# One matmul job per weight tile, and a stage input loaded in four pieces

## The edit

The matmuls of one output block were one operation that named all the weight tiles of the job as read. Now each tile's eight row blocks are an operation of their own, which names its own tile. The order of the matmuls is the same. In stage 4 the load of the 8 MB activation `mT` is cut into four loads with names of their own, and each operation there names the quarter that it reads.

```diff
-                rkeys = [t[1] for t in tiles] + list(job.get("keys", ()))
+                gk = job.get("gkeys")
+
+                def jkeys(g, job=job, gk=gk):
+                    return [gk[g]] if gk is not None else list(job.get("keys", ()))
...
-                        def mm(e, tiles=tiles, cbi=cbi, banks=banks, nk=nk, actT=actT, tok0=tok0, nhalf=nhalf):
-                            for kt in range(nk):
-                                tv = tiles[kt // 8][0]
...
-                        S.add("tensor", mm, reads=rkeys, writes=["pb%d" % b_ for b_ in banks])
+                        for g in range(nk // 8):
+                            def mm(e, tiles=tiles, cbi=cbi, banks=banks, nk=nk, actT=actT, tok0=tok0, nhalf=nhalf, g=g):
+                                tv = tiles[g][0]
+                                for kt in range(g * 8, g * 8 + 8):
...
+                            S.add("tensor", mm, reads=[tiles[g][1]] + jkeys(g), writes=["pb%d" % b_ for b_ in banks])
                         job["ep"](cbi, banks)
...
-                        S.add("tensor", mm, reads=rkeys, writes=["pb%d" % bk])
+                        for g in range(nk // 8):
+                            def mm(e, tiles=tiles, tb=tb, bk=bk, nk=nk, actT=actT, g=g):
+                                tv = tiles[g][0]
+                                for kt in range(g * 8, g * 8 + 8):
...
+                            S.add("tensor", mm, reads=[tiles[g][1]] + jkeys(g), writes=["pb%d" % bk])
                         job["ep"](tb, bk)
...
-            S.dma("sync", mT, mT_d.rearrange("(kt p) t -> p kt t", p=128), writes=["mT"])
+            for g in range(4):
+                S.dma("sync", mT[:, g * 8:(g + 1) * 8, :], mT_d[g * 1024:(g + 1) * 1024, :].rearrange("(kt p) t -> p kt t", p=128),
+                      writes=["mT%d" % g])
...
-            run_jobs(jobs_T2(w_out, 0, D, mT, ["mT"], list(range(8)), make_ep_resid(xw[3072:4096, :], x1_d)))
+            j4 = jobs_T2(w_out, 0, D, mT, [], list(range(8)), make_ep_resid(xw[3072:4096, :], x1_d))
+            for j_ in j4:
+                j_["gkeys"] = ["mT%d" % g for g in range(4)]
+            run_jobs(j4)
```

More of the change, by code:

```diff
@@ L392, in run_jobs @@
                         banks = next_banks(nhalf)
-                        def mm(e, tiles=tiles, cbi=cbi, banks=banks, nk=nk, actT=actT, tok0=tok0, nhalf=nhalf):
-                            for kt in range(nk):
-                                tv = tiles[kt // 8][0]
[L397 to L401, removed]
-                        S.add("tensor", mm, reads=rkeys, writes=["pb%d" % b_ for b_ in banks])
+                        for g in range(nk // 8):
+                            def mm(e, tiles=tiles, cbi=cbi, banks=banks, nk=nk, actT=actT, tok0=tok0, nhalf=nhalf, g=g):
+                                tv = tiles[g][0]
+                                for kt in range(g * 8, g * 8 + 8):
+                                    for hf in range(nhalf):
+                                        ins = e.matmul(PB[banks[hf]][:, :], lhsT=tv[:, kt % 8, cbi * 128:(cbi + 1) * 128],
+                                                       rhs=actT[:, kt, tok0 + hf * 512: tok0 + (hf + 1) * 512],
+                                                       start=(kt == 0), stop=(kt == nk - 1))
+                                return ins
+                            S.add("tensor", mm, reads=[tiles[g][1]] + jkeys(g), writes=["pb%d" % b_ for b_ in banks])
                         job["ep"](cbi, banks)
@@ L406, in run_jobs @@
                         bk = next_banks(1)[0]
[L408 to L413, removed]
-                        S.add("tensor", mm, reads=rkeys, writes=["pb%d" % bk])
+                        for g in range(nk // 8):
+                            def mm(e, tiles=tiles, tb=tb, bk=bk, nk=nk, actT=actT, g=g):
+                                tv = tiles[g][0]
+                                for kt in range(g * 8, g * 8 + 8):
+                                    ins = e.matmul(PB[bk][:, :], lhsT=actT[:, kt, tb * 128:(tb + 1) * 128], rhs=tv[:, kt % 8, :],
+                                                   start=(kt == 0), stop=(kt == nk - 1))
+                                return ins
+                            S.add("tensor", mm, reads=[tiles[g][1]] + jkeys(g), writes=["pb%d" % bk])
                         job["ep"](tb, bk)
```

## The computation

```python
h = rms_norm(x, g_mix[l])
proj = jnp.einsum('bsd,de->bse', h, w_in[l])          # 4096 x 20496
qa, ka, va, qb, kb, vb, f_logit, gate_a, gate_b = jnp.split(proj, split_at, axis=-1)
...
o_a = chunked_relpos_attention(heads_a(qa), heads_a(ka), heads_a(va), rel_bias[l])
o_b = forgetting_attention(heads_b(qb), heads_b(kb), heads_b(vb), log_f)
u_a = jnp.einsum('bse,ed->bsd', o_a, w_branch_a[l])
u_b = jnp.einsum('bse,ed->bsd', o_b, w_branch_b[l])
merged = (jax.nn.sigmoid(gate_a + b_gate[l, :D_MODEL]) * u_a
          + jax.nn.sigmoid(gate_b + b_gate[l, D_MODEL:]) * u_b)
x = x + jnp.einsum('bsd,de->bse', merged, w_out[l])   # 4096 x 4096
h2 = rms_norm(x, g_ffn[l])
hidden = jax.nn.silu(jnp.einsum('bsd,df->bsf', h2, w_gate_ffn[l])) * \
    jnp.einsum('bsd,df->bsf', h2, w_up_ffn[l])        # 4096 x 11008
x = x + jnp.einsum('bsf,fd->bsd', hidden, w_down_ffn[l])
...
return rms_norm(x, g_final)
```

## Where the time went without the edit

| | |
|---|---|
| time before, median of 2 runs | 10916.12 us (10613.11 and 11219.12) |
| the profiled execution's own time | 10604.75 us |
| its span on the slowest core (core 3) | 10603.2 us |
| spans of the 8 cores | 10541.7 to 10603.2 us |
| PE busy | 9766.2 us, 92% |
| ACT, DVE, POOL busy | 1391.3, 1055.3, 767.5 us |
| matmuls | 44544, of them 24832 on L398 and 7680 on L411 |
| mean granted TensorE clock, core 3 | 0.960 |

### Its profile

One profiled execution on the slowest core, in us unless ns is written; L12 is line 12 of the kernel. 1 busy time (PEld: TensorE's weight loads), 2 busy tenths in 40 slices (PEclk: granted clock), 3 DMA queues, 4 the chain that ended last, 5 costly groups with the idle time before them and its releaser, 6 DMA issues.

```text
span 10603.2 us, 106914 instructions; the slowest of 8 cores (10541.7 to 10603.2 us)
## 1 busy us (share of the span) xinstructions
PE 9766.2 (92%) x44544; PEld 4286.1 (40%) x44544; DVE 1055.3 (10%) x988; ACT 1391.3 (13%) x2240; POOL 767.5 (7%) x792
## 2 busy tenths in 40 slices
PE   5989897899999999579999979699999999999995
PEld 3444443444444444222222434344444444444442
DVE  1010100100000000351111110200000000000001
ACT  2020200200000001245554000100000000000000
POOL 0000000000000000110000210000000000000000
PEclk8989898999999999789999989899999999999997
DMA  9696969965555556441112577645544455498888
GB/s 175 111 168 108 172 95 143 167 102 97 90 93 99 99 97 98 83 95 37 37 37 47 119 148 147 166 75 90 90 86 82 83 90 90 71 201 182 176 169 231
DMA packets 991674, 1205.25 MB, mean 114 GB/s; under 512 B 122528, under 2 KB 841408, under 8 KB 978288
## 3 DMA queue, kind: packets, MB, share of 16 engines
q0 software_dynamic: 712192, 726.36, 46.9%
q1 hardware_dynamic: 279008, 472.06, 14.5%
HBM read 1771.41 MB, written 153.22 MB: 182 GB/s over the span
## 4 chain that ended last, share of the span: by engine, by line
PE 87%; DMA 6%; DVE 3%; another core or an unknown queue 1%; issue 1%; SPq 1%; POOL 1%; ACT 0%; DVEq 0%; POOLq 0%; ACTq 0%
PE pb L398 49%; PE pb L411 15%; PE pb L831 10%; PE pb L606 3%; PE pb L675 3%; PE pb L614 2%; PE pb L607 2%; DMA RW<-w_in 2%; DVE RS L341 1%; PE pb L351 1%; SPq L86 1%; DMA out<-RS 1%; PE pb L505 1%; DMA RS<-x_d 1%
## 5 line engine op out<-in xcount | busy, mean ns | idle before, releaser
L398 PE MATMUL pb<-RA,RW 128*128 128x512 bf16 x24832 | 5378.1, 380 | 98.7 <-DMA RW<-w_g 34.7
L398 PEld LDWEIGHTS pb<-RA,RW 128*128 128x128 bf16 x24832 | 2433.0, 98 | 3042.4 <-issue 124.6
L411 PE MATMUL pb<-RW,RA 128*128 128x512 bf16 x7680 | 1695.5, 384 | 150.3 <-DMA RW<-w_in 74.2
L411 PEld LDWEIGHTS pb<-RW,RA 128*128 128x128 bf16 x7680 | 758.3, 99 | 1077.8 <-issue 197.7
L620 ACT ACTIVATE RW<-pb 128x512 bf16<-128x512 f32 x1216 | 720.0, 597 | 763.1 <-PE pb L675 394.0
L614 PE MATMUL pb<-RW 128*128 128x512 bf16 x1216 | 468.1, 385 | 161.1 <-DVE RS L639 81.2
L86 POOL DMA_DIRECT2D RW<-w_in x352 | 308.6, 896 | 3931.1 <-PE pb L398 2460.9
L831 PE MATMUL pb<-RW 128*128 128x512 bf16 x2624 | 570.4, 380 | 5.3 <-DMA RW<-hid_d 5.3
L606 PE MATMUL pb<-RW 128*128 128x512 bf16 x1216 | 470.2, 387 | 8.4 <-DVE RA L632 6.2
L831 PE MATMUL pb<-RW,RA 128*128 128x512 bf16 x2048 | 445.6, 380 | 25.3 <-DMA RW<-w_d 25.3
L442 DVE CAST RS<-pb 128x512 bf16<-128x512 f32 x176 | 121.6, 692 | 3486.8 <-PE pb L411 2227.7
(11 more groups left out here) (77 smaller groups left out, 2417.9 us busy)
## 6 DMA issues: line engine op xcount, KB each, us to landing
RW<-w_in POOLq DMA_DIRECT2D x352, 1024.0 KB, 23.7
RW<-w_g POOLq DMA_DIRECT2D x84, 1024.0 KB, 16.5
RW<-w_u POOLq DMA_DIRECT2D x84, 1024.0 KB, 17.9
RW<-w_d POOLq DMA_DIRECT2D x80, 1024.0 KB, 14.2
RW<-hid_d SPq DMA_DIRECT2D x40, 2048.0 KB
RS<-xw SPq DMA_DIRECT2D x32, 2048.0 KB
RW<-w_out POOLq DMA_DIRECT2D x32, 1024.0 KB, 23.5
x_d<-RS SPq DMA_DIRECT2D x128, 256.0 KB
```

Source lines behind the costliest of these rows:

```text
L398: ins = e.matmul(PB[banks[hf]][:, :], lhsT=tv[:, kt % 8, cbi * 128:(cbi + 1) * 128], rhs=actT[:, kt, tok0 + hf * 512: tok0 + (hf + 1) * 51 ...
L411: ins = e.matmul(PB[bk][:, :], lhsT=actT[:, kt, tb * 128:(tb + 1) * 128], rhs=tv[:, kt % 8, :], start=(kt == 0), stop=(kt == nk - 1))
```

## A guess before measuring

It took TensorE, busy 92% of the span, as the bound. About 25 us from single waits plus 10 us from six w_in waits made 35 us off 10613.11 us: 10,578 us, between 10,515 and 10,640.

## Measured

Run time went down by 0.77%.

The kernel after takes 0.9923 of the time of the kernel before (95% interval 0.9899 to 0.9947): 0.77% less, or 82 us of 10613.11 us, between 56 and 107 us by the interval. The times after were 10521.59 to 10530.83 us, and those of the kernel before beside them 10588.01 to 10640.51 us. The spans of the two profiled executions differ by 72.7 us in the mean over cores, so the true gain may lie somewhat under 82 us. The time lies inside the forecast's range, but the gain is more than twice the forecast 35 us by either figure.

A forecast was written before the change was run, and what follows sets the result against it.

The forecast's parts named there:

- the six waits for w_in: Third chunk and after: transfers are the limit, so only one block's matmuls and slightly earlier ring tiles count, 10 us.
- The head of the last block: Input projection: matmuls on a block's earlier tiles move into the wait, 24 of 32, at most about 5.4 us.
- a few microseconds for the other two: Third chunk and after: a little for ring tiles given back earlier, within the 10 us for six w_in waits.
- 5 and 4 us: Single waits: 5 us for the kernel's first wait for w_in, 4 us for the wait for w_ba.
- the wait for w_out: Single wait for w_out: a block's matmuls on earlier tiles move into it, 5 us, or 7 at 0.24 us each.
- w_g: Single wait for w_g: a block's matmuls on earlier tiles move into it, 11 us.
- w_ba: Single wait for w_ba: a block's matmuls on earlier tiles move into it, 4 us.
- one block's head: At each wait, only the matmuls on one block's earlier tiles move into it: at most about 5.4, 10.9 or 3.6 us.
- The cut of stage 4's load: Stage 4's load of mT: cutting it moves as many bytes as before, so nothing was counted.
- The strongest way to a slower kernel: Some 1,900 new boundaries each break the matmul stream for 0.15 us: 285 us, 10,900 us; doubted. Over 2% slower: 0.03.

## Looking back

### Why the prediction came out within its range, and its gain too small

**The main cause.** The gain is 0.77%, 82 us (56 to 107), and its largest single part comes from one place, the third chunk of the input projection. There eight short jobs of 28 us of matmuls follow four long ones, and each has 4 MB of weights to load. From the first long job to the forget-logit matmuls these twelve jobs took 504.0 us before and 475.6 us after. With the change in these twelve jobs alone they took 472.1 us, and with the change everywhere else but there 503.6 us. A second kernel with the change in them, different only in stage 4, took 469.3 us, so the stretch gives 28 to 35 us. Before, a job gave its four ring tiles back only when its last matmul was done, so the loads for the next job but one began late, and the DMA engines stood still for 19 us (mean over cores) between 1560 and 1800 us. After, they stood still for 0.2 us, and the stream of loads that bounds the stretch began earlier, by the earlier give-back of the last long job.

**The step that failed.** The forecast counted 10 us for the six waits for w_in "in the third chunk and after it", because they "stand in a stretch where the transfers are the limit" and "there the same data set the end". (On core 3 four of the six, 66.7 us in all, are in the third chunk; one of 9.2 us is in the fourth and one of 1.1 us in the second.) On that core the third chunk alone gave 38.8 us. The parts are read from the two timelines: the first load that a short job waited for was asked for 15.8 us earlier (1544.31 and not 1560.08), of which 3.9 us were gained before the chunk, which leaves 11.8. From that issue to the last tile of the last short job it took 245.84 us and not 267.78, 21.9 us less; this core had 21 us of pauses before and none after. The head of the last block gave 30.18 - 25.10 = 5.1 us. The forecast had the last of these right and left a few microseconds for the other two. Without its pauses the stream of loads took as long before as after (267.78 - 21 = 247 us, and 245.84). So transfers did limit the stretch, but not without a pause: a load waited for a ring tile, the tile for the end of a job, and the job for its load. In such a loop a microsecond cut can count once per turn, until the pauses are gone. In the mean over cores the stretch gave 28.4 us, so this term was at least 18 us too small, a little under half of the 38 to 47 us by which the forecast was short. Most of the rest is the lead of 10.6 us before the chunk and the 14.8 us between the fourth chunk and stage 3, where the forecast had 5 and 4 us.

**That the limit was near is what the halves show.** The change has two halves: TensorE starts on a tile as soon as that tile is there (the early start), and it gives a tile back with the last matmul that reads it (the early give-back). With the early start alone the stretch took 485.1 us on cores 0 to 3, where it took 510.6 before and 478.2 after. With the early give-back alone it took 480.6 us on all cores, where it took 504.0 before and 475.6 after. Each alone closed most of the pauses (6 and 2.4 us were left of 19), and their gains do not add up. With the change in the eight short jobs alone, the last long job gave back late as before, and the stretch took 486.4 us on cores 4 to 7, where it took 497.4 before and 473.0 after. That is about as long as with the early start alone, where that job gives back late too.

**The starts of the stages were right.** The forecast gave 5 to 7 us for the wait for w_out, 11 for w_g and 4 for w_ba. From the issue of w_out's first load to the first epilogue of stage 4 it took 65.3 us before and 60.5 after, 4.8 us less. From stage 5's first transpose to the down projection, with the wait for w_g in it, the lead grew by 11.6 us. Both come from the early start: with the early give-back alone the first took 66.1 us and the lead did not grow in the second. On core 3 the wait for w_ba fell from 24.8 to 18.5 us, with 16 matmuls done inside it. That the first output block needs its last tile before the second may begin is seen in full at the start of stage 4: three pieces of eight matmuls, and then the wait for the fourth tile. Inside the wait a piece took up to 3.57 us, 0.45 us for a matmul at a granted clock of 0.50 (twice the usual time), and that cost nothing, since the tile was not there yet. From the last tile to the first epilogue it took 9.2 us before (6324.04 to 6333.20) and 3.7 us after (6265.57 to 6269.3), 5.4 us less, as the forecast had it for one block's head.

**The cut of stage 4's load was right.** It was forecast to bring nothing. With the load in one piece again the kernel took 10517.75 us in one execution, against 10521.59 to 10530.83 with four, and the start of stage 4 59.9 us against 60.5. The Trainium skill (DMA: Bandwidth & Descriptors, Measured (HBM→SBUF, 128 partitions, SWDGE, issued from GpSimd)) advises to keep a DMA at 1 MiB or more for three quarters of the peak rate; it measured another path than this load's. By that rule pieces of 2 MB lie above the mark just as one load of 8 MB does, and this run agrees in that the pieces cost nothing that shows: 60.5 us with them, 59.9 without.

**The cost that was feared did not come.** The strongest way to a slower kernel was a break of 0.15 us at each of some 1,900 new boundaries. The busy time of the matmuls in the long jobs' line went from 5378.1 to 5374.8 us for the same 24,832, and they took 380 ns each as before. Where nothing is waited for, 256 matmuls took 55.43 us before and 512 took 110.68 us after (core 3, fourth chunk, short blocks of 32), 0.217 and 0.216 us each with all that lies between them.

**What stays open.** The lead was 10.6 us already when the third chunk's long jobs began, and grew by 14.8 us between the fourth chunk's forget-logit matmuls and stage 3. On core 3 a wait of 9.2 us before the fourth chunk's last jobs is gone, and the head of the w_ba wait accounts for a few more; the rest was not taken apart. With the early start alone this part took 1624.9 us on cores 0 to 3, against 1637.5 before and 1623.9 after, so it comes with the early start. The change in the twelve jobs alone measured 0.9987 (0.9971 to 1.0002) of the time before, a smaller gain than its trace shows (spans shorter by 29.7 us in the mean). One of its five times, 10615.84 us at a lower granted clock on four cores, makes much of that; without it the ratio would be 0.9977.

### What to carry to other kernels

Before a stretch is called bound by transfers, look whether the DMA engines ever stand still in it, in slices of a few microseconds. A mean hides it: from 1560 to 1800 us the DMA engines of core 3 were busy for 0.95 of the time before, with 21 us of pauses among them. If they do while the compute engine waits for data, the ring is a loop of load, compute and give-back, and it pays to give each buffer back with its own last reader, in the job before the stretch too. The Trainium skill (Trainium Kernel Development and Optimization, Best Practices) asks for double buffering so that DMA and compute overlap. Here the ring held two jobs' worth of tiles and the engines still paused for 19 us of 240, so the grain at which buffers are waited for and given back matters beside their number.

### What the runs showed that was not expected

Waiting for each tile and giving back each tile looked like two remedies for two faults, but either one alone brought well over half of the gain in the stretch (25.5 of 32.4 us on four cores, and 23.4 of 28.4 on eight, where the same code repeats within some 6 us). TensorE was ahead by 75.6 us at the down projection and by 72.7 at the end, but these 3 us are no more than scatter: from there to the end six profiles took 1319.4 to 1322.7 us, with and without the change in the other stages.
